# Moving four modulation products from the projections of the first block to the routing behind its output projection

### What does this kernel compute?

```python
def first_block(x, c, w_ada, b_ada, ...):
    mod = jax.nn.silu(c) @ w_ada[l] + b_ada[l]
    sh1, sc1, gt1, sh2, sc2, gt2 = jnp.split(mod, 6, axis=-1)
    h = modulate(rmsnorm(x, g_norm1[l]), sh1, sc1)
    y = hybrid_mixer(h, w_in[l], ...)
    x = x + gt1[:, None, :] * y
    h = modulate(rmsnorm(x, g_norm2[l]), sh2, sc2)
    y = hierarchical_moe(...)
    x = x + gt2[:, None, :] * y
    return rmsnorm(x, g_final)

def second_block(x, c, ada_w, ada_b, ...):
    cond = jax.nn.silu(c)
    for i in range(DEPTH_2):
        mod = (cond @ ada_w[i] + ada_b[i])[:, None, :]
        shift1, scale1, gate1, shift2, scale2, gate2 = jnp.split(mod, 6, axis=-1)
        h = rmsnorm_2(x, norm1_g[i]) * (1.0 + scale1) + shift1
        ...                                   # attention
        x = x + gate1 * y
        h = rmsnorm_2(x, norm2_g[i]) * (1.0 + scale2) + shift2
        x = x + gate2 * swiglu(h, f_w_in[i], f_w_out[i])
    return rmsnorm_2(x, final_g)
```

### What was edited?

The last group of the second block's first layer (group 5, matrices 20 to 23) is taken out of the sequence of the projections, which now have two matrices each behind `w_in0` to `w_in7`. In the ring and in TensorE's program the four come behind `w_out`: one before the transposes of the norm, one behind the product for `route`, one behind those for `rank`, and one behind the first gathering. The group uses another PSUM bank, its bias is loaded by GpSimd after `x` is updated, VectorE adds it in the middle of the routing, and its rows are turned before the first expert's hidden activations are. The turns of groups 1 to 4 change place: group 1 comes behind `w_in3` (was `w_in2`), group 2 behind `w_in5` as before, group 3 behind `w_in7` (was `w_in6`), and group 4 behind the last head (was `w_in7`). One combination of a scale with a gain (`scales(3)`) moves behind the attention of the second block.

```diff
@@ -55,8 +55,8 @@
 def stream_plan():
 
 
-    after = [2, 3, 2, 3, 2, 3, 2, 3, 0, 0]
-    assert 4 + sum(after) == 24
+    after = [2, 2, 2, 2, 2, 2, 2, 2, 0, 0]
+    assert 4 + sum(after) == 20
     plan = {"ada0": 0}
     plan.update({f"ada_item{n}": n for n in range(4)})
     n, g = 4, 4
@@ -67,7 +67,7 @@
             plan[f"ada_item{n}"] = g
             n += 1
             g += 1
-    for name, k in (("conv_out", 1), ("m_out", 1), ("w_out", 2), ("moe", 3 * NBLK), ("a_qkv", 6), ("ada6", 4), ("ada7", 4),
+    for name, k in (("conv_out", 1), ("m_out", 1), ("w_out", 2), ("ada5", 4), ("moe", 3 * NBLK), ("a_qkv", 6), ("ada6", 4), ("ada7", 4),
                     ("a_o", 2), ("ffn0", 2 * FJ), ("b_qkv", 3), ("ada8", 4), ("b_o", 2), ("ffn1", 2 * FJ)):
         plan[name] = g
         if name[0:3] == "ada":
@@ -372,8 +372,8 @@
                 n = 8 + KC * (q - 2) + c + 1
             eng.wait_ge({"act": ht_act, "dve": ht_dve}[who], n)
 
-        turned_rows = {0: 2, 1: 4, 2: 5, 3: 6, 4: 7, 5: 9, 6: 24, 7: 37, 8: 55}
-        ROWS_AFTER = {2: 1, 5: 2, 6: 3, 7: 4}
+        turned_rows = {0: 2, 1: 4, 2: 5, 3: 6, 4: 8, 5: 15, 6: 24, 7: 37, 8: 55}
+        ROWS_AFTER = {3: 1, 5: 2, 7: 3}
         HALF_NORMS = {1: 0, 4: 1, 5: 2, 6: 3, 7: 4}
         squares_before = {0: 0, 1: 2, 2: 6, 4: 10, 5: 14, 6: 18, 7: 22}
         roots_before = {2: 0, 4: 4, 5: 6, 6: 8, 7: 10}
@@ -551,6 +551,8 @@
             for j in range(2):
                 g = plan["w_out"] + j
                 load(slot(g, KC, 512), kxn(a["w_out"][0])[:, :, j * 512:(j + 1) * 512], g)
+            for n in range(20, 24):
+                ada(n)
 
 
             gate = a["w_e_gate"][0].rearrange("e (p c) n -> e p (c n)", c=KC)
@@ -740,9 +742,9 @@
             for t in range(TT):
                 pool.wait_ge(sq_done, t + 1)
                 root(rstd[:, 0, t:t + 1], stat[:, 0, t:t + 1], stat2[:, 0, t:t + 1], D, RMS_EPS, rstd_done)
-            for g in range(6):
+            for g in range(5):
                 store_rows(g)
-                if g + 2 < 6:
+                if g + 2 < 5:
                     load_bias(g + 2)
                 if g == 1:
                     load_mod(0, 2)
@@ -760,6 +762,7 @@
             pool.wait_ge(merged, 1)
             load_mod(0, 5)
             wait_x(pool, 1)
+            load_bias(5)
             for t in range(TT):
                 pool.wait_ge(sq_done, squares_before[1] + 2 + t + 1)
                 step(pool.tensor_tensor(stat[:, 1, t:t + 1], st4[:, 0, t, 0:1], st4[:, 0, t, 1:2], ALU.add))
@@ -776,6 +779,7 @@
 
             load_mod(1, 2)
             load_gain(7)
+            store_rows(5)
 
 
             read(pool, "slot", 1)
@@ -894,7 +898,7 @@
                 wait_item(pe, g)
                 if n == 0:
                     pe.wait_ge(csb_ready, 1)
-                if n % 4 == 0 and 8 <= n < 24:
+                if n % 4 == 0 and 8 <= n < 20:
 
                     pe.wait_ge(row_done, n // 4 - 1)
                 s = slot(g, 2, 2048)
@@ -1078,7 +1082,7 @@
 
                 if hd == 0:
                     pe.wait_ge(qk_silu, 2 * CC)
-                    pe.wait_ge(row_done, 6)
+                    pe.wait_ge(row_done, 5)
                 if hd >= 2:
                     pe.wait_ge(pt_ready, hd - 1)
                 q_, k_ = qpad[:, hd, 0:S], kpad[:, hd, 0:S]
@@ -1115,7 +1119,7 @@
             w_in(9, 1, g)
             owed[0] += 1
             numerator(3)
-            turn_rows(5)
+            turn_rows(4)
 
 
             g = plan["conv_out"]
@@ -1151,6 +1155,9 @@
                     owed[0] += 1
 
             project("w_out", "wo")
+            for j in range(4):
+                read(pe, "wo", j)
+            partial(20, bank_of("slot", 1))
             norm_feature(1, h)
             for c in range(KC):
                 wait_chunk(pe, 1, c, "act" if c // 2 % 2 == 0 else "dve")
@@ -1163,6 +1170,7 @@
                     last = pe.matmul(o[:, 36 * t:36 * t + 36], hT[:, k, t * P:(t + 1) * P], wr[:, k, :],
                                      start=(k == 0), stop=(k == KC - 1))
             last.then_inc(g_full, 1)
+            partial(21, bank_of("slot", 1))
 
             o = output("rank", 0)
             pe.wait_ge(m_ready, 1)
@@ -1171,6 +1179,7 @@
             pe.matmul(o[:, NE:2 * NE], before[:, :], mm_[:, 1, :], start=False, stop=True)
             pe.matmul(o[:, 2 * NE:3 * NE], ones[:, :], mm_[:, 0, :], start=True, stop=False)
             pe.matmul(o[:, 2 * NE:3 * NE], ones[:, :], mm_[:, 1, :], start=False, stop=True).then_inc(g_full, 1)
+            partial(22, bank_of("slot", 1))
 
 
 
@@ -1260,17 +1269,20 @@
             pe.wait_ge(picked, 1)
             for u in range(2):
                 gather(4 * u, 4, 0, P, u)
+            partial(23, bank_of("slot", 1))
             gate_up(0)
             owed[0] += 1
             for k in range(KC):
                 pe.wait_ge(ga_done, k + 1)
                 gather(k, 1, P, 3 * P, k % 2)
             pe.wait_ge(diag_ready, 1)
+            pe.wait_ge(row_done, 6)
             for z in range(2):
                 pe.matmul(output("slot", z)[:, :], ones[:, :], diag[:, 4 * z:4 * z + 4, :].rearrange("p a n -> p (a n)"),
                           start=True, stop=True).then_inc(g_full, 1)
             pe.wait_ge(g_free["dve"], used_before("aq"))
             pe.wait_ge(ga_done, 2 + KC)
+            turn_rows(5)
             turn_hidden(0, used=0)
             for b in range(BODY):
                 block(b)
@@ -1607,8 +1619,7 @@
             rows_turned(2)
             for j in range(4):
                 take("ga", j, sga[:, j % 2, (j // 2) * 512:(j // 2 + 1) * 512], whole, ACT.Sigmoid)
-                if j % 2:
-                    rows_turned(3 + j // 2)
+            rows_turned(3)
 
             def gb(j):
                 take("gb", j, sgb[:, j % 2, (j // 2) * 512:(j // 2 + 1) * 512], whole, ACT.Sigmoid)
@@ -1642,7 +1653,7 @@
             for c in range(CC):
                 act.activation(uT[:, c, :], uacc[:, c, :], ACT.Silu, bias=col[:, c, 33:34], scale=col[:, c, 32:33])\
                    .then_inc(ut_ready, 1)
-            rows_turned(5)
+            rows_turned(4)
             act.wait_ge(hm_c, 1)
             act.activation(cacc[:, :, :], hm[:, :, :].rearrange("p t (a n) -> p (t a) n", a=2), ACT.Square).then_inc(hm_sq, 1)
             for t in range(TT):
@@ -1696,6 +1707,7 @@
             act.wait_ge(begins_ready, 1)
             window(1)
             window(2)
+            rows_turned(5)
             for b in range(BODY):
                 silu(b + 1)
                 window(b + 3)
@@ -1901,7 +1913,7 @@
                 dve.wait_ge(part_full, g + 1)
                 dve.wait_ge(bias_in[g % 2], 16 * (g // 2 + 1))
                 o = rows_at(g)[0:97, :]
-                b = acc[2] if g == 8 else sc[0 if g >= 6 else g % 2]
+                b = acc[2] if g == 8 else bank_of("slot", 1) if g == 5 else sc[0 if g >= 6 else g % 2]
                 dve.tensor_tensor(o, b[0:97, :], o, ALU.add).then_inc(row_done, 1)
 
             def scales(q):
@@ -2024,7 +2036,6 @@
             add_rows(3)
             u_taps(14, CONV_W)
             add_rows(4)
-            add_rows(5)
 
 
             filled(dve, "lnsum", 0)
@@ -2037,7 +2048,7 @@
             def exponents(hd):
 
                 if hd == 0:
-                    dve.wait_ge(tp_free, turned_rows[4] + 1)
+                    dve.wait_ge(tp_free, turned_rows[3] + 1)
                 filled(dve, "negg", hd)
                 o = bank_of("negg", hd)
                 dve.scalar_tensor_tensor(arg[:, hd % 2, 0:S], o[:, 0:S], rmcol[:, 0, 0, hd:hd + 1], cap[:, :], ALU.add, ALU.min)
@@ -2152,9 +2163,9 @@
                         dve.wait_ge(x_done, TT + t + 1)
                         dve.tensor_tensor(ysum[:, t, :], x[:, t, :], gvec[:, :], ALU.mult).then_inc(y_ready, 1)
 
-            for q in range(1, 4):
+            for q in range(1, 3):
                 scales(q)
-            for g in (4, 5):
+            for g in (3, 4):
                 wait_stored(dve, g)
             residual("wo", 0)
             norm_diag(1)
@@ -2249,6 +2260,7 @@
             now(dve.tensor_tensor(c(38, 2), c(38, 2), c(34, 2), ALU.add))
             now(dve.tensor_tensor(c(38, 2), c(38, 2), c(30, 2), ALU.subtract))
             now(dve.scalar_tensor_tensor(pos, c(38, 2), float(R), c(28, 2), ALU.mult, ALU.add))
+            add_rows(5)
             for z, src in enumerate((pos, wk)):
                 for k in range(2):
                     for t in range(TT):
@@ -2320,6 +2332,7 @@
 
             subtract("a_qkv", 0)
             dve.wait_ge(moe_full, 1)
+            wait_stored(dve, 5)
             add_sums(0)
 
 
@@ -2438,6 +2451,7 @@
             for n in range(1, 4):
                 subtract("a_o", n)
             add_rows(7)
+            scales(3)
             scales(4)
 
             def swiglu(l, projected):
```

### What does the profiler show before the change?

The page is one execution under the profiler, slowest core; times in us unless marked ns, Lnnn a source line. Parts: engine busy times, 40 slices in busy tenths (PEclk is TensorE's granted clock), DMA queues, the critical chain, the costliest instruction groups (busy, mean ns, idle before and its releaser), DMA issues.

```text
span 1542.1 us, 19435 instructions
## 1 busy us (share of the span) xinstructions
PE 1359.9 (88%) x7975; PEld 939.8 (61%) x7975; DVE 601.5 (39%) x1017; ACT 392.5 (25%) x584; POOL 161.4 (10%) x202
## 2 busy tenths in 40 slices
PE   4989998859998898899885995889999987899997
PEld 1764354346544444444443773579999756799997
DVE  1138533251111111111114535655555664555555
ACT  1101031112000000000003434443333435433333
POOL 2000100013122113113211000000000010000000
PEclk8999999969999999999998997999999997899999
DMA  8998982325999999999999354535455563135530
GB/s 344 395 382 340 406 319 110 123 87 196 427 423 427 425 429 425 424 429 425 427 423 365 145 218 183 193 107 179 164 196 211 199 235 134 60 132 195 207 116 27
DMA packets 110679, 410.66 MB, mean 266 GB/s; under 512 B 5768, under 2 KB 50953, under 8 KB 85022
## 3 DMA queue, kind: packets, MB, share of 16 engines
q1 hardware_dynamic: 108046, 403.87, 67.0%
q0 software_dynamic: 2288, 4.93, 1.1%
q10 hardware_dynamic: 288, 1.05, 0.2%
HBM read 408.72 MB, written 1.12 MB: 266 GB/s over the span
## 4 chain that ended last, share of the span: by engine, by line
PE 62%; DMA 24%; DVE 8%; ACT 4%; issue 1%; POOL 1%; SPq 0%; DVEq 0%; ACTq 0%
DMA ring<-in_w_e_up 21%; PE bank L1398 15%; PE bank L1001 9%; PE bank L954 8%; PE bank L1439 7%; PE bank L1195 6%; PE bank L992 4%; PE bank L906 3%; PE bank L1207 2%; PE bank L1229 2%; DMA ring<-in_w_ada 1%; DMA ring<-in_a_w_o 1%; PE bank L1181 1%; PE bank L932 1%; ACT hT L1553 1%
## 5 line engine op out<-in xcount | busy, mean ns | idle before, releaser
L1195 PE MATMUL bank<-ring,hT 128*64 128x256 f32 x2048 | 233.2, 384 | 26.3 <-DMA ring<-in_w_e_up 14.1
L1195 PEld LDWEIGHTS bank<-ring,hT 128*64 128x64 f32 x2048 | 145.9, 137 | 103.9 <-DMA ring<-in_w_e_up 23.5
L1398 PE MATMUL bank<-h_high,w_high_part 128*128 128x256 f32 x640 | 181.2, 283 | 1.5 <-DVE ring_low L2458 1.5
L1398 PE MATMUL bank<-h_high,ring_low 128*128 128x256 f32 x640 | 181.1, 283 | 0.0
L1398 PE MATMUL bank<-h_low,w_high_part 128*128 128x256 f32 x640 | 181.1, 283 | 0.0
L2458 DVE TENSOR_TENSOR ring_low<-ring,w_high_part 128x2048 fp32r<-128x2048 f32 x66 | 150.9, 2292 | 76.5 <-ACT w_high_part L1804 75.4
L1229 PE MATMUL bank<-ring,phase 128*64 128x512 f32 x512 | 119.2, 603 | 21.4 <-DMA ring<-in_w_e_down 16.6
L1804 ACT CAST w_high_part<-ring 128x2048 fp32r<-128x2048 f32 x64 | 121.5, 1904 | 59.1 <-PE bank L1439 59.1
L1398 PEld LDWEIGHTS bank<-h_high,w_high_part 128*128 128x128 f32 x640 | 122.8, 192 | 2.6 <-DVE ring_low L2458 1.9
L1398 PEld LDWEIGHTS bank<-h_low,w_high_part 128*128 128x128 f32 x640 | 122.8, 192 | 0.7
L1398 PEld LDWEIGHTS bank<-h_high,ring_low 128*128 128x128 f32 x640 | 122.8, 192 | 0.0
(11 more groups left out here) (389 smaller groups left out, 1845.6 us busy)
## 6 DMA issues: line engine op xcount, KB each, us to landing
ring<-in_w_e_gate SPq DMA_DIRECT2D x32, 2048.0 KB, 24.2
ring<-in_w_e_up SPq DMA_DIRECT2D x32, 2048.0 KB, 23.3
ring<-in_w_e_down SPq DMA_DIRECT2D x32, 2048.0 KB, 23.2
ring<-in_ada_w SPq DMA_DIRECT2D x24, 2048.0 KB, 10.5
ring<-in_f_w_in SPq DMA_DIRECT2D x44, 1024.0 KB, 7.5
ring<-in_w_ada SPq DMA_DIRECT2D x12, 2048.0 KB, 15.4
ring<-in_f_w_out SPq DMA_DIRECT2D x22, 1024.0 KB, 5.5
ring<-in_w_in SPq DMA_DIRECT2D x10, 2048.0 KB, 15.4
```

The costliest lines, as they stand in the source:

```text
L1195: last = pe.matmul(sc[0][64 * n:64 * n + 64, m * 256:(m + 1) * 256], xw[:, b % 2, k, :], s[:, k, n * 256:(n + 1) * 256], start=(k == 0), s ...
L1398: last = pe.matmul(sc[m][:, u * S:(u + 1) * S], w[z][:, k, u, :], (hhi, hlo)[y][:, k, :], start=(k == 0 and z == y), stop=(k == KC - 1 and ...
```

### How fast was the old version?

| what | value |
|---|---|
| time, median of 3 runs | 1544.5 us (1541.45 to 1544.75) |
| profiled execution: time, span | 1543.89 us, 1542.1 us |
| TensorE busy | 1359.9 us (88%) |
| VectorE, ScalarE, GpSimd busy | 39%, 25%, 10% |
| TensorE 51 to 96 us, granted clock | 44.60 of 45.00 us busy, 1.00 |
| TensorE 103 to 198 us, granted clock | 95.00 of 95.00 us busy, 0.98 |
| TensorE 310 to 348 us, granted clock | 20.31 of 38.00 us busy, 0.60 |
| one issue of a transfer on GpSimd (bias of a group) | 0.57 us |
| 64 matmuls of one expert at full clock | 7.13 us |

### What did the forecast say?

TensorE was taken to bound the kernel up to the routing, the stream of weights the experts. Savings of 7.3 + 4.0 + 1.6 + 0.5 = 13.4 us, net about 13.5, gave 1531 us, range 1526 to 1537.

### Did it help?

The edit saved 0.66% of the run time.

| | time, us |
|---|---|
| before, median of 5 runs | 1544.27 (1541.15 to 1544.75) |
| with the change, median of 5 runs | 1533.32 (1528.53 to 1536.52) |
| ratio | 0.9934, 95% interval 0.9912 to 0.9957 |
| profiled execution with the change: time, span | 1533.58, 1531.7 |

The change makes the kernel 0.7 to 0.8% faster.

The account below looks back on a forecast made before the run.

Parts of the forecast that it names:

- The four products: Projections: four partial products taken out, at 3.64 us for two, save 7.3 us.
- The wait for VectorE and the slow restart: Turn of the second group's rows: the 3.96 us wait goes, and most of the slow projection behind it, 15.69 against 14.08.
- VectorE's taps would not become the limit: End of the projections: VectorE's taps end some 8 us before TensorE wants their sum.
- The products are free in the routing: Routing: the moved products stand in idle stretches; second and third fit 5.45 and 4.37 us even at half clock, 3.6 us.
- The 1.4 us reckoned for the last one: Routing: the last moved product has 2.25 us of idle time and could cost 1.4 us at half clock.
- The clock in the routing recovers sooner: Routing and first expert: the 0.60 clock may recover sooner; 64 expert matmuls took 8.81 us, 7.13 at full clock.
- Slow restarts elsewhere: Outside the removed wait: no new slow restart was priced; only the one behind that wait was counted, as mostly going.
- The bias load costs 0.57 us: GpSimd's chain: one bias load is added, 0.57 us.
- The stream absorbs the ring's shorter lead: Experts: one matrix less ahead, 2 MB or 4.9 us, is absorbed by about 12 us of stream idle before the second expert.

### Why was the prediction right, and where its steps missed?

The forecast was 1531 us with 1526 to 1537, and 1533.3 us were measured, 0.66% less than before (interval 0.43 to 0.88%). The main cause is as forecast: the stage of the projections is bound by TensorE, and two things were taken out of it: four products with a weight matrix (6.2 us when moved alone), and a wait for VectorE with the slow restart behind it (5.7 us when the turn alone was moved). The sum over channels, which ends this stage, started 12.9 us earlier, and a sum of 13.4 us had been given.

**The four products (7.3 us given).** Right, with the price a little high. The forecast took 3.64 us for two; a third behind the same projection took 1.72 us more (5.36 us for three), so four are worth 6.9. With 3.96 us of the wait, 1.6 of the restart and 0.4 for a turn that left the stage, that is 12.9. With only the products moved, and the turn of the first group left behind the third projection, that stage was 6.2 us shorter (with a restart 0.7 us slower than before and a slower turn), and the kernel took 1538.6 us against 1545.7.

**The wait for VectorE and the slow restart (4.0 + 1.6 us given).** Right in this stage. With only the turn moved one projection later, in the kernel before, the stage was 5.7 us shorter and the kernel took 1538.4 us against 1545.7. A step of the change that looks like bookkeeping, the new place of `turn_rows(1)`, made nearly half of what the stage gained. Before, TensorE came to it 3.96 us ahead of VectorE's addition, which stands behind the taps of the short convolution in VectorE's program.

**VectorE's taps would not become the limit.** Right. They ended at 178.2 us, and TensorE wanted their sum at 186.2.

**The products are free in the routing.** Right, in the places that the change gives them. Two ran below full clock (3.12 us at 0.62, 3.64 us at 0.50), as the forecast had allowed, and the work behind all four still had to wait. Cut from 64 recorded matmuls to 14, they left the time from the routing's product to the first expert at 29.2 us against 28.9. The 1.4 us reckoned for the last one did not come, since the clock had risen by then and it took 1.92 us. What the prediction did not see is what the spread is for. With all four in one go in front of the norm the kernel took 1541.3 us: they give back their ring slots at once, four loads of 2 MB are in flight when the last small transfer of the routing weights is issued, and it took 11.3 us in place of 4.0. The routing started 6.0 us later, behind 10.49 us of idle time of TensorE. What was scarce there was not TensorE's idle time but the transfers at 300 us; that the loads delayed the small one is read from this one profile. The Trainium skill, page "DMA: Bandwidth & Descriptors", section "Queues, rings and completion order", says that each DMA engine takes turns between the queues that have work, a packet at a time; the slow landing beside four ring loads agrees with that, and no run here shows the packets' order.

**The clock in the routing recovers sooner.** Right for the first expert, not for the routing. The first expert's 64 matmuls took 7.13 us in place of 8.81. In the four kernels that run any matmul of the moved products just in front of it (the changed kernel, and those with the products alone moved, with the products cut short and with the code shifted) it took 7.13 us, in the three without (the kernel before, and those with the turn alone moved and with all four products in one go) 8.73 to 8.81. The routing's product itself stayed at a granted clock of 0.50 and 7.0 us.

**Slow restarts elsewhere (put at nothing).** This is the step that missed. The forecast counted one slow restart as gone and no other as coming, but the profile with the change has two that the profile before has not. The first projection of the two branches, behind 3.12 us of idle time, took 15.67 us in place of 13.97. It is not the removed restart at a new place: with only the products moved both were slow (16.39 and 15.67 us). It was slow with the turn alone moved, too (15.49 us), and in every profile but the one of the kernel before. The turn of the merged rows was slow as well, which cost 1.1 us; of the five profiles whose TensorE program is the same up to there, three had it slow (3.47 to 3.61 us) and two at full clock (1.09 and 1.14 us for its halves). Why the clock falls at one of two equal idle stretches and not at the other stays open. As one profile stands for the kernel before, it is also open how often that kernel escapes the first of these losses.

**The bias load costs 0.57 us.** About right. From the output projection to the routing it took 0.75 us more, with the issue of 0.59 us on GpSimd and 0.28 us of start-up in front of it on the chain. A second profile of the changed kernel took 1.3 us more than before, since the last small transfer landed after 4.5 us in place of 4.0 or 4.1.

**The stream absorbs the ring's shorter lead.** Right. From the second expert to the scatter before the last it took 435.39 us before and 435.50 after, and the stream moved 10 GB/s in the five microseconds ahead of its steady stretch. The idle time that absorbed it was shorter than the 12 us of the forecast: it was about 8 us before (368 to 376 us) and about 5 with the change (360 to 365 us).

**Not foreseen: the last expert.** 1.6 us of what had been gained was given back between the last two scatters, 21.80 us in place of 20.18, and the last scatter ran at half clock (5.57 us in place of 3.70). TensorE stops there in the middle of 16 matmuls, after ten of them before and after nine with the change, and I read this as a wait for code. Spare matmuls earlier in the program, which move the code on by 48 instructions, took the stop away: 17.74 us, full clock in the scatter, and 1530.6 us in place of 1533.5 for the kernel on the same chip (six runs each, of which one overlaps), although the spare matmuls cost 1.3 us at the first expert. With the products cut short, which takes 100 instructions out, the stop was gone as well (17.78 us). The kernel before has the stop too. The Trainium skill, page "Runtime: NRT & Kernel Launch", section "Instruction fetch mechanics", says that code is fetched in blocks and that a branch to a block not yet there has to wait for it. The trace agrees with it: 3.2 us without a releaser directly behind the branch to the last expert, in every kernel profiled, and a second stop whose place follows the code. The profile's queue of instruction transfers moves one packet 2 to 3 us ahead of each of the two bursts, but does not say for which engine. Meanwhile the loads of the next stage keep the DMA engines at 386 to 393 GB/s and over 100% of share; how much longer that makes a fetch no run shows.

The forecast's net was 13.5 us; the medians give 11.0 (1544.3 to 1533.3) and the spans of the two profiled executions 10.4. The profiles add up so. Gained were 12.9 us at the sum over channels, 2.2 from the routing to the second expert (1.7 of it the first expert's clock), and 1.0 behind the start of the last scatter. Lost were 1.7 in the first projection of the branches, 1.1 in the slow turn, 0.75 ahead of the routing, 1.6 in the last expert, 0.1 in the experts' stream and 0.4 ahead of the second projection. That the forecast lay only 2.5 us above the measured gain is thus in part luck: the losses that it did not see and the gain of 1.0 us behind the last scatter, which it did not see either, partly cancel. That 1.0 us came in spite of the slow scatter (1.9 us). Of the changed work only one short combination of a scale with a gain on VectorE lies there; the granted clock of the fifth 100 us behind that start was 0.93 in place of 0.88, and more was not followed up.

### What carries over to other kernels?

Where one engine bounds a stage, look at every wait that a small operation in its program forces: moving a turn of four transposes one projection later saved nearly as much (5.7 us) as moving four products out of the stage (6.2 us). Work put into idle stretches also decides when its buffers come free, so ask which loads that starts and which small transfer they then meet. And where a program branches while the DMA engines are full, a few instructions more or less in front decide whether an engine stops for code in the middle of a burst: two kernels that differ by 0.2% may differ in nothing else.

### What did the runs show of the hardware?

- A stop inside a run of matmuls, read as a wait for code: the second burst began 5.7 to 5.8 us after the first in the five kernels that had the stop (806.96 and 812.65 us with the change), whether the run was cut after nine or ten, and the stretch between the last two scatters was 2.4 to 4.2 us longer than in the two kernels without it.
- A transfer of 16 KB on GpSimd's queue took 4.1 us to land with no load of 2 MB beside it, 4.0 us with one that had about 1 us to go, and 11.3 us with four in flight.
- Sixteen recorded matmuls of 512 columns that go around four groups of 32 output partitions took 1.92 us, 0.12 us each. The spare ones, all into the same group, took 10.03 us for 23, 0.43 us from one to the next, at the same granted clock of 1.00. So the price of one matmul could not be taken from the row of the sixteen.
- Slow stretches of the clock come again only in part. Two profiled executions of the changed kernel had the same three places at half clock, within 0.01 us of duration; but one of these places, the turn of the merged rows, was at full clock in two of five profiles with the same TensorE program up to there, and a fourth place took 3.12 us in one of the two executions and 3.64 in the other.
